# A hybrid decoder step: cached pages issued between weight units, and the causal mask added by VectorE

## The diff under test

The key pages of sequences 2 to 7 are issued from unit 9 on, half a sequence (8 pages) after each unit, with the wait for scores b - 2 at every odd unit; before, a whole sequence followed units 14, 15, 17 and 18, and the last two followed all units. In the prompt attention the four matmuls that wrote the causal mask into PSUM are gone. VectorE adds the mask to the four diagonal blocks in place, ahead of all four maxima, and `link` makes it wait for the last add. Each of the four query blocks is now one matmul over all its keys, in place of one for the full blocks and one for the diagonal.

```diff
                 for u in range(NRAW, N_IN_U + NRAW):
                     one(l, u, 256 if u == U_KR else UW)
                     if u in (4, 5, 6, 7):
                         pages(l, 0, (u - 4) // 2, ((0, 1), (2, 3))[u % 2])
-                    for b in range(2, 6):
-                        if u == (14, 15, 17, 18)[b - 2]:
-                            sp.wait_ge(*filled(l, f"ds{b - 2}"))
-                            pages(l, 0, b, range(4))
-                for b in range(6, NB):
-                    sp.wait_ge(*filled(l, f"ds{b - 2}"))
-                    pages(l, 0, b, range(4))
+                    elif 9 <= u:
+                        b = (u - 9) // 2 + 2
+                        if b < NB:
+                            if u % 2:
+                                sp.wait_ge(*filled(l, f"ds{b - 2}"))
+                            pages(l, 0, b, ((2, 3), (0, 1))[u % 2])
+                pages(l, 0, NB - 1, (2, 3))
...
                             if q % 2 == 0:
                                 dve.wait_ge(*filled(l, n))
+                            dg = ps(n)[:, q % 2, 128 * q:128 * q + 128]
+                            i = V_.tensor_tensor(dg, dg, const("causal"), ALU.add)
+                        link(i)
+                        for q in range(4):
+                            n = f"s{'AB'[q // 2]}{h}"
                             i = V_.tensor_reduce(STAT[:, 4 + q:5 + q], ps(n)[:, q % 2, 0:128 * (q + 1)], AX, ALU.max)
                         link(i)
...
-                        for q in range(4):
-                            n = f"s{'AB'[q // 2]}{h}"
-                            if q % 2 == 0:
-                                tile(l, n)
-                            mm(ps(n)[:, q % 2, P * q:P * q + P], idt, const("causal"), start=True, stop=False)
-                        if h % 2 == 0:
                             pe.wait_ge(*freed(l, f"q{p}"))
                             pe.wait_ge(*freed(l, f"k{p}"))
                             pe.wait_ge(*at("qk_ready", l, 2 * p + 2))
                         for q in range(4):
                             n = f"s{'AB'[q // 2]}{h}"
-                            for k0, k1 in ((0, P * q), (P * q, P * q + P))[0 if q else 1:]:
-                                last = mm(ps(n)[:, q % 2, k0:k1], QCs[s][:, h % 2, P * q:P * q + P],
-                                          KCs[s][:, h % 2, k0:k1], start=False, stop=k0 == P * q)
+                            if q % 2 == 0:
+                                tile(l, n)
+                            last = mm(ps(n)[:, q % 2, 0:P * (q + 1)], QCs[s][:, h % 2, P * q:P * q + P],
+                                      KCs[s][:, h % 2, 0:P * (q + 1)], start=True, stop=True)
```

## What the kernel has to compute

```python
def mla_attend_causal(q_lat, q_rope, ckv, k_rope):
    ...
        s = (jnp.einsum('bqhr,bkr->bhqk', ql, ckv) + jnp.einsum('bqhd,bkd->bhqk', qr, k_rope)).astype(jnp.float32)
        qpos = start + jnp.arange(MLA_Q_BLOCK)
        s = jnp.where(kpos[None, :] <= qpos[:, None], s, NEG_INF)
        p = jax.nn.softmax(s, axis=-1).astype(ckv.dtype)
        return jnp.einsum('bhqk,bkr->bqhr', p, ckv)

def mla_attend_paged(q_lat, q_rope, ckv, k_rope, pool_lat, pool_rope, page_table):
    past_lat = pool_lat[page_table].reshape(DB, -1, R)
    past_rope = pool_rope[page_table].reshape(DB, -1, MLA_ROPE)
    s_past = jnp.einsum('bqhr,bkr->bhqk', q_lat, past_lat) + jnp.einsum('bqhd,bkd->bhqk', q_rope, past_rope)
    ...
    return jnp.einsum('bhqk,bkr->bqhr', p_past, past_lat) + jnp.einsum('bhqk,bkr->bqhr', p_new, ckv)
```

## Baseline

| what | value |
|---|---|
| median of 3 runs | 1519.72 us (1518.03 to 1520.06) |
| profiled execution: own time, span | 1520.06 us, 1518.0 us |
| mean granted TensorE clock | 0.959 |
| busy share PE, DVE, ACT | 92%, 52%, 34% |
| chain that ended last | PE 82%, SyncE's queue 6%, issue 4%, DVE 4%, ACT 3% |
| unit of 512 KB, issue to landing | 3.5 us |
| one split into WH on ScalarE, into WL on VectorE | 1.06 us, 1.22 us |
| mask matmuls (line 1530) | x128, 19.2 us busy |
| score matmuls (line 1538) | x224, 39.4 us busy |
| maxima (line 1052) | x64, 28.5 us busy |

### Profiler output for the unedited kernel

The page is one execution under the profiler, slowest core; times in us unless marked ns, Lnnn a source line. Parts: engine busy times, 40 slices in busy tenths (PEclk is TensorE's granted clock), DMA queues, the critical chain, the costliest instruction groups (busy, mean ns, idle before and its releaser), DMA issues.

```text
span 1518.0 us, 28455 instructions
## 1 busy us (share of the span) xinstructions
PE 1398.6 (92%) x11664; PEld 1294.0 (85%) x11664; DVE 785.3 (52%) x1331; ACT 521.6 (34%) x795; POOL 22.4 (1%) x43
## 2 busy tenths in 40 slices
PE   7998887789999999999999889776999999999997
PEld 7987555469999999999998875554899999999996
DVE  5545344325666535666534553443366664366654
ACT  5232244314433323334432413433153332233332
POOL 1000000000000000000100000000000000000000
PEclk9999889989999999999999997899899999999998
DMA  9336211342232233222471552024322222323222
GB/s 344 106 108 164 80 28 34 108 138 84 84 98 91 77 98 111 85 74 90 146 235 57 146 152 68 1 65 115 115 85 96 86 88 87 104 97 98 66 88 74
DMA packets 86707, 154.55 MB, mean 102 GB/s; under 512 B 12913, under 2 KB 45842, under 8 KB 86450
## 3 DMA queue, kind: packets, MB, share of 16 engines
q1 hardware_dynamic: 84002, 142.90, 30.5%
q0 software_dynamic: 2576, 9.84, 1.7%
HBM read 146.31 MB, written 6.58 MB: 101 GB/s over the span
## 4 chain that ended last, share of the span: by engine, by line
PE 82%; SPq 6%; issue 4%; DVE 4%; ACT 3%; DMA 1%; DVEq 0%; ACTq 0%
PE PS L1227 65%; SPq L338 4%; PE PS L1538 2%; PE PS L1631 2%; PE PS L1236 1%; PE PS L1243 1%; PE PS L1252 1%; ACT PR L659 1%; ACT WH L438 1%; PE PS L1316 1%; PE PS L1520 1%; SPq L332 1%; PE PS L1485 1%; PE PS L1530 1%; PE PS L1467 1%
## 5 line engine op out<-in xcount | busy, mean ns | idle before, releaser
L1227 PE MATMUL PS<-XNH,WH 128*128 128x260 f32 x2176 | 449.0, 288 | 14.9 <-DVE WL L748 9.2
L1227 PE MATMUL PS<-XNH,WL 128*128 128x260 f32 x2176 | 442.6, 285 | 0.0
L1227 PE MATMUL PS<-XNL,WH 128*128 128x260 f32 x2176 | 442.2, 285 | 0.0
L748 DVE TENSOR_TENSOR WL<-RAW,WH 128x1024 fp32r<-128x1024 f32 x200 | 244.8, 1224 | 252.8 <-ACT WH L438 252.8
L438 ACT ACTIVATE WH<-RAW 128x1024 fp32r<-128x1024 f32 x200 | 211.8, 1059 | 475.4 <-PE PS L1227 474.5
L1227 PEld LDWEIGHTS PS<-XNH,WH 128*128 128x128 f32 x2176 | 338.9, 190 | 20.6 <-issue 14.6
L1227 PEld LDWEIGHTS PS<-XNH,WL 128*128 128x128 f32 x2176 | 338.4, 190 | 0.5
L1227 PEld LDWEIGHTS PS<-XNL,WH 128*128 128x128 f32 x2176 | 337.6, 189 | 0.5
L1227 PE MATMUL PS<-HL,WH 128*128 128x260 f32 x704 | 142.0, 283 | 0.0
L1227 PE MATMUL PS<-HH,WL 128*128 128x260 f32 x704 | 141.5, 282 | 0.0
L1227 PE MATMUL PS<-HH,WH 128*128 128x260 f32 x704 | 141.2, 282 | 0.0
(11 more groups left out here) (241 smaller groups left out, 1293.1 us busy)
## 6 DMA issues: line engine op xcount, KB each, us to landing
RAW<-in_units SPq DMA_DIRECT2D x136, 512.0 KB, 3.5
KT<-in_kat SPq DMA_DIRECT2D x256, 80.0 KB, 2.2
KA<-in_ka SPq DMA_DIRECT2D x256, 64.0 KB, 1.8
RAW<-in_units SPq DMA_DIRECT2D x32, 384.0 KB, 3.1
RAW<-in_units SPq DMA_DIRECT2D x32, 320.0 KB, 2.8
X<-in_x SPq DMA_DIRECT2D x16, 260.0 KB, 4.3
C<-in_const POOLq DMA_DIRECT2D x1, 2196.0 KB, 10.6
out_y<-X SPq DMA_DIRECT2D x8, 260.0 KB, 7.1
```

What stands on the lines that cost most here:

```text
L748: V_.tensor_tensor(WL[:, u % NHL, :], RAW[:, u % NRAW, :], WH[:, u % NHL, :].bitcast(F32), ALU.subtract)\
L1227: i = mm(ps(name)[0:rows, hb, 0:HB], w, x[:, x0_ + k, hb * HB:(hb + 1) * HB], start=(first and k == k0 and s == 0), stop=(last and k == k1 ...
```

## Expected

The prediction took the chain of waits to bound the kernel: 2 x (6.5 us for late weights + 3 us for the mask) = 19 us, less a little for slack, giving 1537 us, 8 times in 10 within 1526 to 1546.

## Measured

Run time went up by 2.9%.

The changed kernel takes 1565.41 us (median, 1559.5 to 1566.78) against 1519.89 us of the kernel before: a ratio of 1.0289, 95% interval 1.0256 to 1.0322. It is 45.5 us slower, and the profiled spans differ by 46.9 us (1564.9 against 1518.0 us).

A forecast was written before the change was run, and what follows sets the result against it.

The forecast's parts named there:

- both places: In each layer, on the chain of waits: the input projection with the latent pages, and the first heads of the prompt attention.
- the late weights: Input projection: SyncE issues weight units 10 and 11 behind a wait and page loads, costing 6.5 us per layer.
- the mask: First heads of the prompt attention: about +1.1 us in heads 0, 2 and 4, nothing in 1 and 3; about 3 us per layer.
- The step that failed there: Input projection: unit 11's split comes 6.5 us later, and unit 10, some 3.5 us late, is contained in that.
- The term: Input projection: the delay of unit 11, landing near 105 us against a split at 98.45 us before, 6.5 us per layer.
- The mask, VectorE's side: Prompt attention: four adds of about 0.28 us and two maxima (0.62 us) after the last scores, maxima about 1.2 us later.
- The mask, TensorE's side: Prompt attention: four matmuls (8 records) fewer per head save about 1.1 us of TensorE; even heads wait for copies there anyway.
- Earlier pages: Input projection: issuing pages sooner gains nothing, since no score matmul of before waited for a page.
- Heads 5 to 7: Late prompt attention: these heads add nothing, hidden behind the value pages whose issue on SyncE ends the attention at 311 us.

## Review

### Why the prediction was wrong

It had the direction right and both places, and it missed the size: 17 us forecast, 45 us measured. It was the price of each place that failed: for the late weights it had 13 us in both layers together, and the page part alone cost 28 us; for the mask it had 6 us, and the mask part alone cost 15.6 us.

**The main cause: the load of unit 10 behind a wait.** SyncE now waits for score group 0 and issues 8 page loads before it issues weight unit 10. That unit's split on ScalarE started at 101.95 instead of 88.98 us, and the gap from score group 1 to group 2 grew by 12.0 us in layer 0 and 13.2 us in layer 1. With the page part alone the kernel took 1547.62 us, ratio 1.0185: 28 of the 45 us. With the same interleaving begun one unit later it took 1526.44 us, ratio 1.0045. So most of the cost was neither the interleaving nor the traffic, but which load stood behind the wait and the pages. Of the 7 us that remained, the trace shows unit 11, now the late one: ScalarE waited 5.42 us for it, where it had waited 3.50 us for TensorE before.

**The step that failed there.** The prediction named the cause and worked out SyncE's times well (unit 10 issued near 96 us and unit 11 near 101; the trace has 97.99 and 103.24). It then counted unit 10 as 3.5 us late, a figure that fits the moment when TensorE would take up unit 10, about 98.45 us, and took unit 11's split, 6.5 us late, for the larger delay. But the weights reach TensorE through ScalarE and VectorE, and these had come to unit 10 at 88.98 and 90.07 us: by the prediction's own times the unit would land at 99.5 us, 10.5 us too late for its split. Everything behind that split in their programs waited with it: the copies of score groups 0 and 1, at 107.50 instead of 94.53 us, and the evacuation of unit 8. TensorE stopped for 9.55 us in the middle of unit 9, for a PSUM slot that those copies free, and ran at half speed for some 5 us behind the stop. Unit 11's load held up nothing: its split, at 112.61 us, waited 4.69 us for TensorE. The term was 6.5 us a layer and measured 12 to 13 us. The Trainium skill, in "Perfetto Trace Analysis", section "Tensor Engine Instruction (MATMUL, LD_WEIGHTS)", calls ScalarE's and VectorE's execution strict FIFO; the trace agrees, the copies moved by 12.97 us and the split ahead of them by the same 12.97 us.

**The mask, VectorE's side: right in kind, too large.** The prediction had the maxima 1.2 us later per head, 6 us a layer before anything is saved. With VectorE's adds and late maxima alone, the first exponential came 2.49 us after the last score in every head, against 1.43 to 1.73 us before: +1.06 us in head 0, +0.76 to +0.82 us in the next four, 4.2 us a layer. In head 1 before, the maxima were ready at 218.07 us and the exponential started at 218.34 us, as ScalarE first copied the transposes (line 650 from 217.97 us, 0.48 us).

**The mask, TensorE's side: wrong.** The prediction took matmul times at the pace that they had before, so that odd heads would come out even and 3 us a layer remain. The mask part alone cost 5.1 and 6.6 us a layer in the first heads, and 15.6 us in all (ratio 1.0100); in the whole change the first heads lost 8.2 us in each layer. What was missing is the granted clock, the share of TensorE's full speed that it was given: 1.0 is 2.4 GHz, 0.5 is 1.2 GHz. From the first query matmul to `dp1` it was 0.89 in both layers before, 0.82 and 0.80 with the mask part alone, 0.78 and 0.78 with the whole change. The scores of one head then took 4.28 us where 2.37 us do at full speed. The clearest sign: with TensorE's mask matmuls taken out, and nothing put in their place on VectorE, the kernel was slower, 1533.52 us, ratio 1.0095, at a clock of 0.84 and 0.77.

How much of the loss the clock accounts for can be read from the chain of waits. In the first heads of layer 0 its five groups of score matmuls took 12.25 us before and 15.61 us in the whole change, and its three groups of value matmuls (line 1631), whose work is the same, 8.14 and 11.85 us. In layer 1 it was 12.18 and 15.55 us, 8.18 and 11.96 us. At full speed the merged scores take as long as the split ones (2.40 and 2.43 us in head 0, 2.43 and 2.36 us in head 3), so about 7 of the 8.2 us a layer went to the lower clock. An estimate from the windows agrees: a granted clock of 0.89 over 62.5 us is about 14 us at half speed, 0.78 over 70.6 us about 31 us, and the 17 us more cost at most 8.5 us. The rest, about 1 us a layer, is what TensorE's savings leave of VectorE's 4.2 us, where the prediction had 3 us. No run holds the clock fixed, and each of these sums is from one execution.

**Rightly foreseen.** Earlier pages were to buy nothing: before, TensorE had not waited for a page ahead of any score group. Heads 5 to 7 were to hide behind the value pages, and with the mask part alone they did: 62.5 and 61.5 us from `dp1` to the output projection, 61.9 and 62.9 us before. In the whole change that stretch took 64.8 and 64.3 us, so 1 to 3 us a layer showed.

**What stays open.** Why the clock falls is not settled. Removing TensorE's mask matmuls lowered it, and lengthening VectorE's path alone lowered it too (0.83 and 0.85). Each of these halves alone cost nearly as much as both (13.8 and 14.6 us against 15.6 us), so their costs do not add up. Filling TensorE's waits in even heads with matmuls, with the mask part alone, did not raise the clock (0.80 and 0.80, 1538.75 us). Nor does TensorE's idle time order it: in that run TensorE stood idle for 16.7 us of the first heads at 0.80, and with VectorE's path alone lengthened for 20.4 us, in layer 1, at 0.85. The wait for the exponentials in every head was not filled. And differences of 2 us in this stretch mean little: with the pages begun one unit later and the attention unchanged it took 62.4 us in layer 0 and 64.6 us in layer 1, at 0.89 and 0.87.

### What to carry to other kernels

Put the price of a late load at the first in-order engine that touches it, and ask what else stands behind it there: ScalarE was due to split unit 10 9.5 us before TensorE wanted the unit, and held up copies that had nothing to do with it. Before a wait that hangs on compute goes ahead of a load in the same issuing queue, count which loads are already in flight; here one unit more ahead of the wait was worth 21 us. And taking work off TensorE in a stretch full of waits is not sure to save its time: read the granted clock of that stretch before and after.

### What the runs showed of the hardware

- The same work, the scores of one head in four merged float32 matmuls, took 2.37 us and 4.28 us in one execution, at the two levels of TensorE's clock, 2.4 and 1.2 GHz. The Trainium skill, in "TensorE: Matmul & The Clock Gate", "What's actually happening", names just these two states; the trace agrees, the granted clock over the two groups was 1.00 and 0.50. The times differ by 1.8 and not by 2; why is not shown.
- Fewer matmuls took longer: with the mask matmuls taken out and nothing put in their place, 212 records of the first heads of layer 1 were busy for 49.60 us, where 282 were for 46.95 us before, with the granted clock at 0.77 and 0.89.
- Merging score matmuls, 8 float32 records a head instead of 14 over the same columns, gave nothing that shows: 2.40 us for the 8 and 2.43 us for the 14 in head 0, 2.43 and 2.36 us in head 3, all at full speed.
